# Rounding and splitting each streamed weight unit in one operation of 1024 columns

## The edit

The rounding and the subtraction of a unit become one operation of 1024 columns each, with one signal. Where the callers ask for the first half, the whole unit is now done, and where they ask for the second half, nothing is done. Rounding waits until both halves of the unit two before are used. TensorE waits once per unit, ahead of its first half. The ring's loads wait for the same event in the new count.

```diff
--- before.py
+++ after.py
@@ -136,28 +136,27 @@
 
     def round(self, act, c, j, halves=(0, 1)):
 
+        if 0 not in halves:
+            return
         g = self.g0 + j
-        for i in halves:
-            if i == 0:
-                act.wait_ge(self.loaded[g % NS], 16 * (c + (g // NS + 1)))
-            if not (static(c) and NS * c + g < 2):
-                act.wait_ge(self.used, 2 * NS * c + (2 * g + i - 3))
-            h = slice(i * HALF, (i + 1) * HALF)
-            nc = self.nc
-            nc.scalar.activation(self.hi[:, g % 2, h], self.ring[:, g % NS, h], ACT.Copy).then_inc(self.rounded, 1)
+        act.wait_ge(self.loaded[g % NS], 16 * (c + (g // NS + 1)))
+        if not (static(c) and NS * c + g < 2):
+            act.wait_ge(self.used, 2 * NS * c + (2 * g - 2))
+        self.nc.scalar.activation(self.hi[:, g % 2, :], self.ring[:, g % NS, :], ACT.Copy).then_inc(self.rounded, 1)
 
     def subtract(self, dve, c, j, halves=(0, 1)):
+        if 0 not in halves:
+            return
         g = self.g0 + j
-        for i in halves:
-            dve.wait_ge(self.rounded, 2 * NS * c + (2 * g + i + 1))
-            h = slice(i * HALF, (i + 1) * HALF)
-            self.nc.vector.tensor_tensor(self.lo[:, g % 2, h], self.ring[:, g % NS, h], self.hi[:, g % 2, h].bitcast(F32),
-                                         ALU.subtract).then_inc(self.split, 1)
+        dve.wait_ge(self.rounded, NS * c + (g + 1))
+        self.nc.vector.tensor_tensor(self.lo[:, g % 2, :], self.ring[:, g % NS, :], self.hi[:, g % 2, :].bitcast(F32),
+                                     ALU.subtract).then_inc(self.split, 1)
 
     def half(self, pe, c, j, i):
 
         g = self.g0 + j
-        pe.wait_ge(self.split, 2 * NS * c + (2 * g + i + 1))
+        if i == 0:
+            pe.wait_ge(self.split, NS * c + (g + 1))
         h = slice(i * HALF, (i + 1) * HALF)
         return self.hi[:, g % 2, h], self.lo[:, g % 2, h]
 
@@ -184,12 +183,12 @@
                 if cycles:
                     with eng.Fori(0, cycles) as i:
                         for j in range(NS):
-                            eng.wait_ge(self.split, 2 * NS * i + 2 * (a + j - NS + 1))
+                            eng.wait_ge(self.split, NS * i + (a + j - NS + 1))
                             eng.dma_start(self.ring[:, (a + j) % NS, :], src[NS * i + (a + j - first)])\
                                .then_inc(self.loaded[(a + j) % NS], 16)
                 for g in range(a + NS * cycles, b):
                     if g >= NS:
-                        eng.wait_ge(self.split, 2 * (g - NS + 1))
+                        eng.wait_ge(self.split, g - NS + 1)
                     eng.dma_start(self.ring[:, g % NS, :], src[g - first]).then_inc(self.loaded[g % NS], 16)
             first += n
```

## The program it belongs to

```python
def swiglu(h, w1, w2):
    a, b = jnp.split(h @ w1, 2, axis=-1)
    return (jax.nn.silu(a) * b) @ w2
...
x = ffn_sublayer(x, m, 0, ...)            # twice per layer, for x and ctx; D_FF = 2816
u = h @ w_in[l]                           # 1024 x 3072
y = concatenate([conv, pool, attention]) @ w_out[l]
...
q = (hblk @ w_q)                          # experts: top 16 of 16384, 8 heads
a = gelu(einsum('btd,btpkd->btpk', hblk, w_down[eidx]))
return einsum('btpk,btpkd->btd', w * a, w_up[eidx])
```

## Baseline

| | before |
|---|---|
| median of three, us | 3275.17 |
| lowest, highest, us | 3272.27, 3280.6 |
| span of the profiled execution, us | 3272.8 |
| TensorE matmul busy, us | 2973.5 (91%) |
| TensorE weight load busy, us | 2452.4 (75%) |
| VectorE busy, us | 2261.6 (69%) |
| ScalarE busy, us | 1210.8 (37%) |
| GpSimd busy, us | 256.4 (8%) |
| rounding: count, busy us, mean ns | 1272, 802.6, 631 |
| subtracting: count, busy us, mean ns | 1272, 870.7, 689 |
| mean granted TensorE clock | 0.936 |

### One profiled run, no edit

One profiled execution on the slowest core, in us unless ns is written; L12 is line 12 of the kernel. 1 busy time (PEld: TensorE's weight loads), 2 busy tenths in 40 slices (PEclk: granted clock), 3 DMA queues, 4 the chain that ended last, 5 costly groups with the idle time before them and its releaser, 6 DMA issues. The chain is left out here.

```text
span 3272.8 us, 48711 instructions
## 1 busy us (share of the span) xinstructions
PE 2973.5 (91%) x15462; PEld 2452.4 (75%) x15462; DVE 2261.6 (69%) x4833; ACT 1210.8 (37%) x2244; POOL 256.4 (8%) x367
## 2 busy tenths in 40 slices
PE   7999998988999989999798998688387999999998
PEld 2687876656888758888667997477366999999997
DVE  0999984456999977657645665635798767777775
ACT  1322223343222232222445445334124444544454
POOL 1000001310000000000120000000086000000000
PEclk9999999899999999999898998869658999999999
DMA  6345442203544535445322555203100555555553
GB/s 246 129 173 174 168 162 78 66 20 110 180 167 173 175 110 185 145 147 173 119 71 78 185 183 198 95 1 111 57 0 7 183 188 187 186 186 186 187 186 121
DMA packets 107687, 449.67 MB, mean 137 GB/s; under 512 B 11952, under 2 KB 12592, under 8 KB 94256
## 3 DMA queue, kind: packets, MB, share of 16 engines
q1 hardware_dynamic: 93744, 347.46, 32.1%
q0 software_dynamic: 13824, 100.67, 8.5%
HBM read 447.04 MB, written 1.05 MB: 137 GB/s over the span
## 5 line engine op out<-in xcount | busy, mean ns | idle before, releaser
L147 ACT ACTIVATE weight_hi<-weight_ring 128x512 fp32r<-128x512 f32 x1272 | 802.6, 631 | 1331.4 <-PE bank L206 1329.7
L154 DVE TENSOR_TENSOR weight_lo<-weight_ring,weight_hi 128x512 fp32r<-128x512 f32 x1272 | 870.7, 689 | 561.1 <-ACT weight_hi L147 546.1
L204 PE MATMUL bank<-operand_hi,weight_hi 128*128 128x256 f32 (+1 forms) x3168 | 1070.7, 338 | 78.0 <-DVE operand_lo L214 69.8
L205 PE MATMUL bank<-operand_lo,weight_hi 128*128 128x256 f32 (+1 forms) x3168 | 1042.8, 329 | 0.0
L206 PE MATMUL bank<-operand_hi,weight_lo 128*128 128x256 f32 (+1 forms) x3168 | 1042.6, 329 | 0.0
L204 PEld LDWEIGHTS bank<-operand_hi,weight_hi 128*128 128x128 f32 x3168 | 609.8, 192 | 168.6 <-issue 81.8
L205 PEld LDWEIGHTS bank<-operand_lo,weight_hi 128*128 128x128 f32 x3168 | 611.6, 193 | 61.8 <-issue 9.6
L206 PEld LDWEIGHTS bank<-operand_hi,weight_lo 128*128 128x128 f32 x3168 | 611.2, 193 | 50.9
L485 DVE SCALAR_TENSOR_TENSOR extension_ffn<-extension_ffn,silu_c 128x256 f32<-128x256 f32 x1008 | 423.8, 478 | 5.1
L204 PE MATMUL bank<-hidden_hi_ffn,weight_hi 128*128 128x512 f32 (+1 forms) x704 | 264.9, 376 | 4.8 <-DVE arena L725 4.7
L205 PE MATMUL bank<-hidden_lo_ffn,weight_hi 128*128 128x512 f32 (+1 forms) x704 | 256.7, 365 | 0.0
(11 more groups left out here) (226 smaller groups left out, 2761.0 us busy)
## 6 DMA issues: line engine op xcount, KB each, us to landing
weight_ring<-in_ffn SPq DMA_DIRECT2D x272, 512.0 KB, 3.3
weight_ring<-in_experts SPq DMA_DIRECT2D x256, 512.0 KB, 3.3
extension_ffn<-in_w_mods POOLq DMA_DIRECT2D x90, 1024.0 KB, 5.1
weight_ring<-in_w_mix SPq DMA_DIRECT2D x56, 512.0 KB, 3.3
weight_ring<-in_w_second SPq DMA_DIRECT2D x52, 512.0 KB, 3.5
arena<-in_w_mods POOLq DMA_DIRECT2D x6, 1024.0 KB, 5.2
extension_mixer<-in_rel_bias SPq DMA_DIRECT2D x2, 1536.0 KB, 6.3
arena<-in_x SPq DMA_DIRECT2D x1, 2048.0 KB, 8.0
```

Source lines behind the costliest of these rows:

```text
L147: nc.scalar.activation(self.hi[:, g % 2, h], self.ring[:, g % NS, h], ACT.Copy).then_inc(self.rounded, 1)
L154: self.nc.vector.tensor_tensor(self.lo[:, g % 2, h], self.ring[:, g % NS, h], self.hi[:, g % 2, h].bitcast(F32), ALU.subtract).then_inc(se ...
L204: nc.tensor.matmul(out, a_hi, b_hi, start=start and n == 0, stop=False)
L205: nc.tensor.matmul(out, a_hi, b_lo, start=False, stop=False)
```

## A guess before measuring

TensorE was taken to bound the kernel wherever weights stream. The terms 4 + 8 + 8 + 11 - 5 = +26 us gave 3301 us, 8 times in 10 between 3272 and 3340 us.

## On the chip

Change in run time: +1.0%.

| | before | after |
|---|---|---|
| median of four, us | 3276.1 | 3309.15 |
| lowest, highest, us | 3272.27, 3280.6 | 3307.71, 3312.11 |
| ratio, with 95% interval | | 1.0105 (1.0091 to 1.0119) |
| span of the profiled execution, us | 3272.8 | 3310.5 |
| ScalarE, VectorE busy, us | 1210.8, 2261.6 | 1081.8, 2181.0 |

The account below looks back on a forecast made before the run.

Parts of the forecast that it names:

- TensorE bounds the streaming stages: Wherever weights stream: TensorE waits only 5.3 us for the split remainder, so shorter splitting alone can give back little.
- The chain of some 2.6 us: Expert stage: rounding then subtraction just fits 2.8 us per unit or stalls up to 0.1 us per unit pair; 4 us.
- The worst case of 30 us: Expert stage: the upper figure for stalls over 128 pairs, beside the 4 us counted.
- The addition behind the whole subtraction: Narrow feed-forward output part: the next product in that bank waits, roughly 0.2 us for 16 units, 0.6 for 8; 8 us.
- Twelve turns from up to down units: Feed-forward parts: gating at each of 12 up-to-down turns comes up to 1.2 us later; about 8 us.
- Eleven stage ends: Ends of eleven stages: each closes about 1 us later; 11 us.
- VectorE, nearly full in the wide stages with modulation: Wide feed-forward stages: gain up to 5 us; in the strongest other way VectorE had paced TensorE, giving 3262 us.

Follow-up runs that it names:

- both halves at the early place: Kernel before, its two 512-column halves both placed where the first half stood, ahead of silu, gating and additions: 3280.81 us against 3274.86, ratio 1.0018.
- whole operations, behind the additions: Changed kernel's 1024-column operations placed where the second half stood, after silu, gating and addition; against the kernel before: 3299.71 us against 3274.86, ratio 1.0079.

## Afterwards

### Why the prediction was right: what follows the last use of a unit grew longer

**The main cause.** Call rounding and subtraction of a unit its split. While weight units follow each other steadily, the split has slack, and one whole operation per unit costs almost nothing: in the expert stage 713.3 us became 714.6. But at every stage end, at every turn from up to down units, and where short units follow each other, other work waits for the split in VectorE's line. Before, half a unit was rounded and subtracted while TensorE still used the other half of the unit two before. With whole units nothing starts before TensorE is done, and rounding and subtraction stand in a row. Measured at the end of the first layer's mixer product: the tail (from TensorE's last product to the end of VectorE's work) and TensorE's idle time there; then what all eleven stage ends added to TensorE's starts, and the whole kernel:

| kernel | tail, us | TensorE idle, us | eleven stage ends, us | slower by |
|---|---|---|---|---|
| before | 1.47 | 2.97 | | |
| both halves at the early place | 2.14 | 3.16 | 2.4 | 0.18% |
| whole operations, behind the additions | 2.38 | 3.87 | 7.8 | 0.79% |
| only the subtraction whole | 2.67 | 3.69 | 5.6 | 0.74% |
| halves, but rounding waits for the whole unit | 2.73 | 4.29 | 10.4 | 0.78% |
| the change | 3.10 | 4.17 | 11.4 | 1.05% |
| only the rounding whole | 3.17 | 4.72 | 13.7 | 1.09% |

Longer tails go with higher costs, but a tail at one place is no measure of the whole: the three kernels between 0.74% and 0.79% can't be told apart by their intervals and have quite different costs at the stage ends. The kernel with whole operations behind the additions pays elsewhere too, in the projection (5.4 us of lag against 2.8 with the change) and in the expert scores (3.2 against 1.2). Changing a single wait, so that rounding starts only when the whole earlier unit is used, with all operations left at 512 columns, made the kernel 3298.75 us against 3275.07; that alone is some 24 us of the change's 33. Making only the subtraction whole cost about as much, so the parts don't add up; that each fills slack which the other then lacks is the likely reason, but no run parts them further.

Step by step:

- *TensorE bounds the streaming stages, and waits of 5.3 us for the subtraction leave little to gain.* Right. In the profiled runs ScalarE and VectorE lost 129 and 81 us of busy time, and TensorE gained none of it.
- *The chain of some 2.6 us just fits into the expert stage's 2.8 us per unit, 4 us lost.* Right in kind, too high: 713.3 us became 714.6. The whole subtraction took 1.22 us as estimated, the whole rounding 1.06 instead of 1.15. The worst case of 30 us did not follow from its own 0.1 us for each of 128 pairs, which is 13.
- *The addition behind the whole subtraction stalls the narrow output part, 8 us.* Right in kind, too high: at the full clock units of 2.16 us became 2.64, and the three parts lost 5.9 us, of which 1.5 were the clock that fell behind the last turn.
- *Twelve turns from up to down units cost 8 us.* Right in sum, wrong in spread: only six of them cost anything, 7.7 us. In the earlier wide parts the lag doesn't move.
- *Eleven stage ends cost about 1 us each, 11 us.* Right: eight cost 0.7 to 1.7 each and three 0.5, 11.4 us.
- *VectorE, nearly full in the wide stages with modulation, gives back up to 5 us.* Wrong. The matmuls of the kernel after start 6.3 us behind those of the kernel before at both ends of a stretch of 350 us in which VectorE was 93% busy: although its work shrank (332.7 to 327.0 us), nothing was won, so TensorE, not VectorE, set the pace.
- *Missing from the sum:* the clock. 5.9 us of the 37.7 that the profiled runs differ by are matmuls at another granted clock. Missing too: the last units of the projection, with matmuls of 280 columns, which now wait 0.94 us for the subtraction, twice, and cost 2.2 us, and 3.3 us in the retrieval stage, where no unit is split and TensorE's weight loads wait for GpSimd (6.8 us instead of 1.8). Their cause stays open.

The sum was +26 us, the measured difference 33 (37.7 between the profiled runs, from which the parts are taken). The mechanism was right; that the total came so near is in part luck, as its errors partly cancel: the gain of 5 us that did not come and 11 us that it left out (clock, projection, retrieval) stand against some 6 us too many in the expert stage and the narrow output parts. About 1 us of the traces' difference stays unexplained, besides the 3.3 us whose place is known and cause is not.

### What to carry to other kernels

Merging two operations is worth nothing on engines with slack, and what it merges is also a dependency: look at the moments when the pipeline has no next unit to hide behind (stage ends, phase changes, the shortest unit) and add up what follows the last use in a row. The wait that a merged operation coarsens can cost more than its length: alone it made this kernel 0.78% slower. Keeping the finer wait is not enough either: with roundings in halves and only the subtraction whole the kernel was 0.74% slower. A loop's steady state can look untouched, as 713.3 against 714.6 us here, while the kernel pays 1% at its seams.

### What the runs showed of the hardware

**A longer gap can be paid twice.** Sixteen matmuls of the norm that follows the first layer's mixer product took 8.83 us before and 10.16 after, with the same operands and the same pace of ScalarE feeding them. Busy time and granted clock of that stretch, before and then after:

```profile
761.60:770.50 8.90, 8.83 (x16) 3.55 (x16) 0.00 (x0) 4.91 (x8) 0.97 (x2) 0.81 0.76 285
```
```profile
766.60:776.80 10.20, 10.16 (x16) 4.05 (x16) 0.00 (x0) 4.85 (x8) 0.92 (x2) 0.70 0.63 237
```

Behind the window's length stand the busy times of five engines with their counts, and then the granted clock: 0.81 and 0.70, a mean of stretches at 1.2 and at 2.4 GHz. TensorE had idled 2.97 us before it in the one and 4.17 in the other. 1.2 us of idle time thus became 2.6 us of lag. The Trainium skill, page "TensorE: Matmul & The Clock Gate", section "Part 1: The HAM clock gate", says that the clock falls to half after idle time and comes back only with activity. The trace agrees.

It is not so at every stage end. Behind the second layer's mixer product the idle time grew from 2.64 to 3.66 us, and the sixteen matmuls took 5.41 us before and 5.37 after. Nor does the idle time alone decide: at the first place the same matmuls took 8.69 us behind 3.87 us of idle time (whole operations placed behind the additions), and at the end of the second of three wide feed-forwards 8.64 us behind 5.46 us (only rounding's wait made coarser) but 9.72 behind 5.32 (only the subtraction whole). So the cost of a longer gap can't be forecast to the microsecond from these runs.

**Merging saved less time than the durations say.** Two half roundings that ran one right behind the other took 1.15 us together, not twice 0.63, since they overlap; one whole took 1.06. A merged pair so saves 0.09 us of ScalarE's time in a row, where the mean durations promise 0.2. On VectorE two half subtractions in a row took 1.28 us (their starts 0.60 apart) and one whole 1.22, a saving of 0.06 where the mean durations promise 0.15.
